# First layer's tokens and memory scaled as rows, and the samples' branches combined in four strips of 256 columns

## The chip, the cores and the metric

The kernel runs on one core of one Trainium2 chip. The metric is device time in microseconds (us) from the start of the program to its end, the median of several runs. The core has five engines that run their own instruction lists: TensorE (PE, with its weight loads shown apart as PEld), VectorE (DVE), ScalarE (ACT), GpSimd (POOL) and SyncE (SP). They wait for one another and for transfers on semaphores. An engine runs its list strictly in order, so an instruction that waits holds up all that stands behind it on that engine.

## What is computed

One step of a decoder trunk with two layers, for a prompt of 256 tokens and for 8 samples of one token each; both share all weights. Everything is float32. Cut to what matters here:

```python
u = rmsnorm(x, norm_mix[i])                         # x * rsqrt(mean(x*x) + eps) * g
mk, mv = rmsnorm(mem, norm_mem[i]) @ w_mem_kv[i]     # memory keys and values, 256 rows
# layer 0: mLSTM heads of u @ w_in_a (a gate block first), beside attention to mk, mv
# layer 1: sparse attention; for every sample and head three branches of the past:
s_c = q @ k_cmp ;  o_c = softmax(s_c) @ v_cmp        # compressed past, 127 rows
o_s = softmax(q @ k_sel) @ v_sel                     # 16 chosen blocks of 64 rows
o_w = softmax(q @ k_win) @ v_win                     # window of 512 rows
h   = gate_c * o_c + gate_s * o_s + gate_w * o_w
x  += concat(h, mem_attention(...)) @ w_out[i]
# then a dense SwiGLU (layer 0), top-2-of-8 experts (layer 1), and a final rmsnorm
```

## The kernel before, in words

All engines' programs are written out by hand, in one order, with semaphores between them. Names that the steps below use:

**Start of layer 0.** SP loads a first part of the constants (identity, ones), the prompt's rows `xin` (256 x 1024, in two blocks of 128 partitions), the samples' rows `xsin` (8 x 1024), the memory rows `min_`, the rows of all norm gains and the convolution weights (`grow`, `cwrow`, `hgrow`), the rest of the constants, and then the weights chunk by chunk into a ring of three slots (`gxa` the gate block, `mkv0` the memory's key and value weights, `q0`, ...). PE turns `xin` and `xsin` into columns with transposes (DVE copies them to `xT`), then the memory (ACT copies to `memT` and squares to `mem_sq`), then the gain rows. Sums of squares over the model width are matmuls with a matrix of ones (`norm(0, NT)` for the tokens, eight more for the memory); DVE adds eps and takes the reciprocal, ACT the root (`root`), and DVE scales `xT` to `uT` with gain and root, and `memT` to `mem_u_a` in two passes. PE then computes the gates of the mLSTM from `gxa` (8 columns of weights against 256 tokens, twice, and the samples), the memory queries `xq`, and the memory's keys and values (`mem_project`, whose two outputs DVE copies out with `mem_rows_dve`). Then the loop over 16 head blocks of q and k begins (`a_part`, `qk_mm`).

POOL waits until the last row transpose of the start (`set_mm` 17) and then loads the samples' states `n0` and `m0` and the gate biases (`ld_gb`). DVE waits for `ld_gb` before it takes the gates out of PSUM, forms log-forget values with ACT, then the low parts of `uT` and of the first three weight blocks (`ua_l`, `low_weights`), and only then the memory's keys and values. The first block of the q/k loop on PE waits for those.

**The samples' attention in layer 1.** A loop over the samples b = 0 to 7. For each, PE turns the past keys (`turn`, ten groups of four transposes, ACT copies them back), computes the scores of sample b + 1 (`scores_s`), turns the weights (`turn_weights_s`) and multiplies them with the values (`vals`), 32 partitions for each of four groups of keys; DVE copies the result to `o4[b]` and prepares the scores (`softmax_s`), ACT takes exponentials (`weights`). SP loads the past of sample b + 1 and the window of sample b when `vals(b - 2)` is done. The four groups of keys of one sample have their own maxima and sums; `factors` on DVE works them out for many samples at once, PE turns them (`cm_b0`, `cm_b`), DVE spreads them (`fmat`), and `combine` on PE multiplies `o4[b]` (as 128 x 128 weights) with 6 columns of factors, for two halves j of the heads, two branches and each sample. `combine` runs for samples 0 to 5 after `scores_s(7)` (`EARLY = 6`) and for 6 and 7 at the end. The compressed branch is turned (`compressed_turn`) and multiplied (`compressed_values`) in the same end part, and DVE adds both into `mixT`, for which the output projection (`wob0`, first chunk of `w_out`) waits. SP loads `wob1` and `wob2` after `vals(6)`, and `wob0`, whose slot holds the compressed values, after `compressed_values`; the first expert weights come behind these.

**After it.** The output projection, the router and eleven blocks of experts follow, each gated by what came before it.

PE's program at the end of an iteration of the sample loop:

```python
if b == EARLY:
    pe.wait_ge(*done("cm_g0"))
    pe.wait_ge(S("o_s"), EARLY)
    for j in range(2):
        combine(j, kvS[0:EARLY], fnew_0, range(EARLY), fmat_0)
    compressed_turn()
```

## Time and profile before

| | us |
|---|---|
| time, median of 3 runs | 1881.78 (1879.88 to 1882.52) |
| span of the profiled execution | 1883.3 |
| TensorE busy | 1778.7 (94% of the span) |
| VectorE busy | 1330.4 (71%) |
| ScalarE busy | 925.6 (49%) |
| GpSimd busy | 78.6 (4%) |

The span runs from the first to the last instruction of the profiled execution. It is 1.5 us above the median of the runs and 0.8 us above the highest; no other time of that execution is shown. TensorE is busy nearly all the time, and the chain that ended last runs through it for 75% of the span. Busy does not mean fast: TensorE's clock has two levels, 2.4 and 1.2 GHz, and the column PEclk (1.00 or 0.50) says which was granted. The trace starts with no entry for it, so the 1.00 of the first microseconds says nothing.

### The profile page before, as it was taken

To read this page: it belongs to the slowest core of one execution; us is meant where nothing else is said; L and a number is where in the kernel's file an instruction comes from. 1 tells how busy PE (TensorE), PEld (TensorE's weight loads), DVE (VectorE), ACT (ScalarE), POOL (GpSimd) and SP (SyncE) were. 2 spreads that over 40 slices of the span, in tenths; PEclk is the share of its full clock that TensorE was granted. 3 is DMA by queue.
4 is the path that set the end of the run, shared out by engine and by line. 5 is a ranking of instruction groups with operands and counts; after the bars stand their busy time and mean duration, and the time that the engine had idled before them with its cause. 6 is when DMAs were issued, how large, how long until landed. Compare 5 with 4: busy or idle time off the path is not lost.

```text
span 1883.3 us, 29037 instructions
## 1 busy us (share of the span) xinstructions
PE 1778.7 (94%) x10616; PEld 1449.7 (77%) x10616; DVE 1330.4 (71%) x1812; ACT 925.6 (49%) x1271; POOL 78.6 (4%) x107
## 2 busy tenths in 40 slices
PE   8999988999999799999988888999999999999998
PEld 5775667999877578877655676888888888888774
DVE  4764877877465567768542365898888888888866
ACT  3333211000033246766455234777777878787553
POOL 0100010000100100000000001000000000000020
PEclk9999979999999789989889787999999999999999
DMA  5546455775661343333869355999999999999890
GB/s 199 197 156 164 105 126 183 262 265 157 190 224 45 140 135 110 115 108 117 287 235 362 124 190 186 359 389 383 371 366 385 390 365 367 378 397 367 302 317 25
DMA packets 191917, 449.47 MB, mean 239 GB/s; under 512 B 12115, under 2 KB 77903, under 8 KB 190426
## 3 DMA queue, kind: packets, MB, share of 16 engines
q1 hardware_dynamic: 183042, 405.31, 60.7%
q0 software_dynamic: 8768, 42.76, 7.1%
q8 instruction: 64, 1.05, 0.2%
q14 instruction: 43, 0.35, 0.1%
HBM read 433.40 MB, written 29.38 MB: 246 GB/s over the span
## 4 chain that ended last, share of the span: by engine, by line
PE 75%; DVE 5%; issue 3%; ACT 2%; DMA 1%; SPq 1%; DVEq 0%; ACTq 0%
PE bank L2810 67%; PE bank L2813 7%; ACT arena L3393 1%; SPq L2664 1%; DMA arena<-in_cache_nsa 1%; DVE arena L1791 1%; DMA ring<-in_cache_nsa 0%; DMA ring<-in_w_moe_gu 0%; ACT ring L3393 0%; DVE ring L2331 0%; DVE uT L3086 0%; DVE rtmp L3082 0%; DVE uT L1791 0%; DVE arena L945 0%; DVE arena L1729 0%
## 5 line engine op out<-in xcount | busy, mean ns | idle before, releaser
L2810 PE MATMUL bank<-arena_r 128*128 128x448 f32 (+3 forms) x3450 | 836.2, 350 | 11.4 <-DVE uT_r L3364 4.6
L2810 PEld LDWEIGHTS bank<-arena_r 128*128 128x128 f32 (+1 forms) x3450 | 619.7, 187 | 79.4 <-issue 18.5
L3393 ACT ACTIVATE arena_r<-ring 128x1792 fp32r<-128x1792 f32 (+3 forms) x232 | 370.4, 1613 | 200.8 <-PE bank L2810 190.6
L2130 DVE TENSOR_TENSOR ring_r<-ring,arena_r 128x1792 fp32r<-128x1792 f32 (+1 forms) x198 | 400.0, 2050 | 58.3 <-ACT arena_r L3393 57.1
L3393 ACT ACTIVATE arena<-bank 64x256 f32<-64x256 f32 (+11 forms) x416 | 176.0, 432 | 309.6 <-PE bank L2810 165.9
L2810 PE MATMUL bank<-arena 128*128 128x256 f32 (+16 forms) x1486 | 254.0, 365 | 7.4 <-ACT arena L3393 4.0
L2810 PE MATMUL bank<-ring_r,arena_r 128*128 128x448 f32 (+1 forms) x770 | 225.9, 374 | 0.0
L2810 PEld LDWEIGHTS bank<-arena 128*128 128x128 f32 (+9 forms) x1486 | 163.9, 165 | 68.5 <-issue 42.7
L2810 PE MATMUL bank<-arena_r,ring_r 128*128 128x264 f32 (+1 forms) x704 | 202.0, 287 | 0.0
L2130 DVE TENSOR_TENSOR arena_r<-arena,arena_r 128x1792 fp32r<-128x1792 f32 (+1 forms) x66 | 126.9, 1936 | 55.6 <-ACT arena_r L3393 54.2
L2810 PEld LDWEIGHTS bank<-ring_r,arena_r 128*128 128x128 f32 x770 | 144.7, 188 | 19.9
L2813 PE MATMUL bank<-consts_sb,arena 128*128 128x128 f32 (+6 forms) x740 | 121.8, 292 | 35.1 <-ACT arena L3393 10.6
L2813 PEld LDWEIGHTS bank<-consts_sb,arena 128*128 128x128 f32 (+6 forms) x740 | 88.1, 145 | 69.5 <-issue 28.9
L2810 PEld LDWEIGHTS bank<-arena_r,ring_r 128*128 128x128 f32 (+1 forms) x704 | 130.9, 186 | 0.0
L3393 ACT ACTIVATE arena_r<-arena 128x1792 fp32r<-128x1792 f32 (+2 forms) x67 | 108.1, 1631 | 44.1 <-PE bank L2810 30.7
L2813 PE MATMUL bank<-consts_sb,ring 128*128 128x128 f32 (+1 forms) x648 | 108.7, 297 | 11.9 <-DMA ring<-in_cache_nsa 3.1
L3393 ACT ACT_TABLE_LOAD x52 | 66.7, 1283 | 102.7 <-DVE rtmp L3082 84.9
L2810 PE MATMUL bank<-uT_r,arena_r 128*128 128x264 f32 x384 | 110.5, 288 | 0.0
L2813 PEld LDWEIGHTS bank<-consts_sb,ring 128*128 128x128 f32 (+1 forms) x648 | 80.9, 154 | 37.2 <-issue 10.4
L1791 DVE COPY arena<-bank 64x256 f32<-64x256 f32 x168 | 71.6, 426 | 44.8 <-PE bank L2813 26.6
L760 DVE TENSOR_TENSOR ring_r<-ring,arena_r 128x2048 fp32r<-128x2048 f32 (+1 forms) x30 | 75.2, 2506 | 1.0
L2810 PEld LDWEIGHTS bank<-uT_r,arena_r 128*128 128x128 f32 x384 | 72.9, 190 | 0.0
(468 smaller groups left out, 1714.2 us busy)
## 6 DMA issues: line engine op xcount, KB each, us to landing
ring<-in_w_moe_gu SPq DMA_DIRECT2D x132, 896.0 KB, 6.7
ring<-in_w_moe_d SPq DMA_DIRECT2D x55, 1024.0 KB, 6.9
ring<-in_cache_nsa SPq DMA_DIRECT2D x176, 256.0 KB, 4.4
arena<-in_w_moe_gu SPq DMA_DIRECT2D x44, 896.0 KB, 6.7
ring<-in_w_ffn_gu SPq DMA_DIRECT2D x22, 1024.0 KB, 7.7
arena<-in_cache_nsa SPq DMA_DIRECT2D x80, 256.0 KB, 5.9
ring<-in_w_in_a SPq DMA_DIRECT2D x8, 1536.0 KB, 8.4
ring<-in_w_ffn_d SPq DMA_DIRECT2D x8, 1408.0 KB, 7.7
```

What stands on the lines that cost most here:

```text
L760: link(V.tensor_tensor(low, value, high, ALU.subtract), signal)
L1791: link(V.tensor_copy(*piece(t, 1, r)), "xe1", r == 1)
L2130: V.tensor_tensor(unit_low(c), unit_slot(c), unit_high(c), ALU.subtract).then_inc(S("m_sp"), 1)
L2664: sp.dma_start(past_row(b, l), page_rows(number, 1)).then_inc(S(f"ld_g{b % 3}"), 16)
L2810: return nc.tensor.matmul(out, lhsT, rhs, start=first, stop=last, **kw_)
L2813: return nc.tensor.transpose(out, in_, ident[0:n, 0:n])
L3393: return nc.scalar.activation(out, in_, fn, **kw_)
```

## The change

Two parts that don't touch each other.

**Start.** The sums of squares are no longer taken from columns with matmuls, but from rows: ACT squares `xin`, `xsin` and later `min_` and sums along the row (`accum_out`), DVE and ACT form three (later two) columns of 1/rms, and DVE scales the rows themselves (`xn`, `xsn`). PE transposes the raw rows (for `xT`, which is still needed as the residual) and then, a second time, the scaled rows; taking these out of PSUM, ACT and DVE in turn apply the gain and give `uT`. The memory's columns are not scaled by 1/rms at all: its keys and values are, as rows, when they leave PSUM. The gate matmuls write two strips of one bank, and the memory's transposes 2 to 7 stand between them. The gains' and the convolution's rows are loaded by POOL instead of SP, the rest of the constants after the first three weight chunks, and POOL's loads of `n0`, `m0` and the gate biases now wait for the convolution rows' transpose (`cr_mm`, which stands between the two halves of `xq`) and for the memory's squares (`m_ss`).

**Samples.** `EARLY` is 4. The output of the combination has the 12 heads (32 partitions a sample) as rows and 256 columns, so one bank holds four samples in four strips: factors are the weights (12 columns), `o4[b]` is what moves (256 columns). The compressed branch is added in the same banks. The first four samples are combined at b = 5, the compressed turn moves to b = 4; at the end remain the second half, one copy by DVE, two transposes a half (`turn_sum`) and four copies into `mixT`. SP waits for `wob0`'s slot before it loads `wob1` and `wob2`.

```diff
+            for k in range(KT):                       # PE, start
+                if k == 3:
+                    pe.wait_ge(*done("gn_ev"))
+                if k >= 4:
+                    pe.wait_ge(*u_ready(k - 4))
+                turn_rows(bank[4 + k % 4], xn, xsn, slice(k * P, k * P + P)).then_inc(S("ut_mm"), 1)
-            norm(0, NT)
-            pe.wait_ge(*done("mt_ev", KT))
             for k in range(KT):
-                m = mm(bank[0][:, 0:NMEM], ones, mem_sq[:, k, :], k == 0, k == KT - 1)
-            m.then_inc(S("nrm_mm"), 1)
...
+                pe.wait_ge(*u_ready(k))
+                for g in range(2):
+                    mm(bank[2][32 * g:32 * g + MH, 0:TP], w[:, k, MH * g:MH * g + MH], uT[:, k, 0:TP], k == 0, k == KT - 1)
+                m = mm(bank[3][64:64 + TS, 0:2 * MH], uT[:, k, TP:NT], w[:, k, 0:2 * MH], k == 0, k == KT - 1)
+                if k >= 2:
+                    turn_memory(k)
...
+                if j == 0:
+                    tr(bank[6][0:MD, 64:128], cwrow, 64)
+                    tr(bank[6][0:MD, 128:136], hgrow, MH).then_inc(S("cr_mm"), 1)
...
-            pool.wait_ge(*done("set_mm", 17))
+            for row, name in ((0, "norm_mix"), (16, "norm_mem"), (32, "norm_ffn")):
+                load("ld_rows", grow[row:row + 16, :], I[name].rearrange("a (k p) -> (a k) p", p=P))
...
+            pool.wait_ge(*done("cr_mm"))
+            pool.wait_ge(*done("m_ss", 2))
             load("ld_st", n0, I["state_mlstm_n"][0])
...
-            def combine(j, rows, new, samples, factors):
+            def add_new(half, rows, new):
                 for br in range(2):
+                    mm(o_sum[half], new[:, br, :], rows[:, 3 + 2 * br, :], False, False)
+            def add_past(half, factors):
+                for br in range(2):
+                    for s in range(4):
+                        m = mm(o_sum[half][32 * s:32 * s + NQ, :], factors[:, br, s, :],
+                               o4[4 * half + s][:, 256 * br:256 * br + 256], False, br == 1)
...
-                if b == EARLY:
+                if b == EARLY + 1:
                     pe.wait_ge(*done("cm_g0"))
-                    pe.wait_ge(S("o_s"), EARLY)
-                    for j in range(2):
-                        combine(j, kvS[0:EARLY], fnew_0, range(EARLY), fmat_0)
-                    compressed_turn()
+                    compressed_values(0)
+                    add_new(0, kvS[0:EARLY], fnew_0)
+                    add_past(0, fmat_0).then_inc(S("cm_a0"), 1)
+                if b == EARLY + 2:
+                    compressed_values(1).then_inc(S("oc_mm"), 1)
```

How the instructions stand on two engines at the places that matter. First POOL at the start of the program, before (each line is one transfer, or `x2` of them; in brackets what it waits for; `turn_mm` counts PE's transposes, `copied` ACT's copies):

```order
L3522 DMA arena<-in_state_mlstm_n 8x768 [waits turn_mm]
L3522 DMA arena<-in_state_mlstm_m 8x8
L3522 DMA arena<-in_b_gate_a 8x1 x2
L3522 DMA arena<-in_b_gate_a 8x16
L3527 DMA out_mem_k_p<-mem_all 128x256 [waits mkv_ev]
```

and after:

```order
L3618 DMA arena<-in_norm_mix 16x128
L3618 DMA arena<-in_norm_mem 16x128
L3618 DMA arena<-in_norm_ffn 16x128
L3618 DMA arena<-in_norm_final 8x128
L3618 DMA arena<-in_conv_a 64x96
L3618 DMA arena<-in_head_norm_a 8x96
L3618 DMA arena<-in_state_mlstm_n 8x768 [waits copied,turn_mm]
L3618 DMA arena<-in_state_mlstm_m 8x8
L3618 DMA arena<-in_b_gate_a 8x1 x2
L3618 DMA arena<-in_b_gate_a 8x16
L3623 DMA out_mem_k_p<-mem_all 128x256 [waits mkv_ev]
```

Six row loads stand ahead of the state and bias loads, and these wait for a transpose that comes later in PE's list than the one before, and for ACT.

DVE, where it waits for those biases (`pool_in`), before:

```order
L3086 SCALAR_TENSOR_TENSOR uT<-xT,gain,rstd 128x264 [waits nrm_rs,nrm_rc]
L3086 SCALAR_TENSOR_TENSOR uT<-xT,gain,rstd 128x264 x7
L3101 TENSOR_SCALAR rtmp<-bank 128x256 [waits nrm_mm,once_dve]
L3102 RECIPROCAL rtmp<-rtmp 128x256 [waits dve]
L3104 TENSOR_TENSOR memT<-memT,rstd 128x2048 [waits nrm_rs,nrm_rc]
L3105 TENSOR_TENSOR arena<-memT,gain 128x2048 [waits nrm_out]
L3107 MEMSET arena 128x64 [waits mem_u]
L3108 MEMSET arena 128x8 [waits dve]
L3112 TENSOR_SCALAR arena<-bank,arena 8x256 [waits pool_in,proj_mm,dve]
```

and after:

```order
L3159 TENSOR_SCALAR arena<-arena,small 128x1024 [waits once_dve] x2
L3163 TENSOR_SCALAR uT<-bank,gain 128x264 [waits turn_mm,copied,once_dve]
L3163 TENSOR_SCALAR uT<-bank,gain 128x264 [waits turn_mm,once_dve] x3
L3166 TENSOR_SCALAR arena<-memT,gain 128x256 [waits copied,once_dve]
L3166 TENSOR_SCALAR arena<-memT,gain 128x256 [waits copied,dve] x7
L3169 TENSOR_SCALAR small<-small 128x2 [waits copied,mem_u]
L3170 RECIPROCAL small<-small 128x2 [waits dve]
L3172 MEMSET arena 128x64 [waits once_dve]
L3173 MEMSET arena 128x8 [waits dve]
L3177 TENSOR_SCALAR arena<-bank,arena 8x256 [waits pool_in,proj_mm,dve]
L3178 TENSOR_SCALAR arena<-bank,arena 8x256 [waits dve]
```

The reciprocals over 256 columns and the two passes over 2,048 are gone, and the wait for the biases stands at the same point of the list, ahead of everything that leads to the q/k loop.

PE from the scores of sample 7 to the output projection (`s_e` are the exponentials of sample 7, `once_dve` here the factors), before:

```order
L2810 MATMUL bank<-uT,arena 32x128 x7
L2810 MATMUL bank<-arena 128x36 [waits o_s,once_dve]
L2810 MATMUL bank<-arena 128x36
L2810 MATMUL bank<-arena 128x6 x6
L2810 MATMUL bank<-arena,memT 128x6 x4
L2810 MATMUL bank<-arena,mem_all 128x6 x2
L2810 MATMUL bank<-arena 128x36 x2
L2810 MATMUL bank<-arena 128x6 x6
L2810 MATMUL bank<-arena,memT 128x6 x4
L2810 MATMUL bank<-arena,mem_all 128x6 x2
L2813 MATMUL bank<-consts_sb,ring 127x12 x8
L2813 MATMUL bank<-consts_sb,arena 128x128 [waits pt_ev,s_e]
```

and after:

```order
L2835 MATMUL bank<-uT,arena 32x128 x7
L2835 MATMUL bank<-ring 32x256 x4
L2838 MATMUL bank<-consts_sb,arena 128x128 [waits pt_ev,s_e]
L2838 MATMUL bank<-consts_sb,arena 128x128 x4
...
L2835 MATMUL bank<-arena 128x256 x2
L2838 MATMUL bank<-consts_sb,rtmp 128x128 x2
L2835 MATMUL bank<-memT,arena 12x256 [waits once_act,once_dve]
L2835 MATMUL bank<-mem_all,arena 12x256 x3
L2835 MATMUL bank<-memT,arena 12x256
L2835 MATMUL bank<-mem_all,arena 12x256 x3
L2838 MATMUL bank<-consts_sb,rstd 128x128 [waits once_dve]
L2838 MATMUL bank<-consts_sb,rstd 128x128
```

Between the scores and the turn of sample 7's weights, 28 matmuls and 8 transposes have become 4 matmuls of 32 x 256; the combination of four samples stands one sample earlier, and that of the other four at the end.

## Rows read from the trace of the kernel before

**Rows 1.** Busy time by stretch: engines' busy us (instructions), PEclk, DMA share, GB/s

```profile
1050.00:1086.00 36.00, 34.17 (x264) 27.80 (x263) 14.19 (x41) 5.60 (x11) 0.00 (x0) 0.73 0.36 124
1300.00:1400.00 100.00, 100.00 (x489) 87.73 (x488) 87.17 (x60) 76.13 (x61) 0.00 (x0) 1.00 1.00 377
...
1088.00:1090.00 2.00, 2.00 (x6) 1.49 (x6) 1.93 (x3) 1.94 (x3) 0.00 (x0) 0.50 0.00 0
```

**Rows 2.** Timeline, end of sample loop: start, us, engine, line, operation [idle before <-releaser]

```profile
1052.41 1.93 PE L2810 MATMUL bank<-ring,arena 128*32 128x256 f32 x32
1057.22 2.06 PE L2810 MATMUL bank<-arena 6*128 6x36 f32 x16
1060.81 0.40 ACT L3393 ACTIVATE arena<-arena,small 128x128 f32<-128x128 f32 x1
...
1067.43 0.81 PE L2813 MATMUL bank<-consts_sb,ring 12*127 12x12 f32 x3
...
1069.23 1.33 PE L2813 MATMUL bank<-consts_sb,arena 128*128 128x128 f32 x5
1071.60 2.80 PE L2810 MATMUL bank<-arena 128*32 128x256 f32 x32 [0.18 <-DVE arena L2065]
1071.87 0.41 DVE L2097 TENSOR_REDUCE arena<-bank 8x64 f32<-8x256 f32 x1
1074.76 3.74 PE L2810 MATMUL bank<-ring 127*128 127x6 f32 x32
1076.64 0.35 DVE L2105 TENSOR_TENSOR arena<-arena,consts_sb 8x192 f32<-8x192 f32 x1
1083.97 0.84 DVE L2119 TENSOR_TENSOR arena<-bank,arena 64x32 f32<-64x32 f32 x4 [4.87 <-PE bank L2810]
1084.86 5.65 PE L2810 MATMUL bank<-arena,ring 128*128 128x264 f32 x12 [1.00 <-DVE arena L2119]
```

**Rows 3.** Timeline of the start

```profile
6.84 8.75 PE L2813 MATMUL bank<-consts_sb,arena 128*128 128x128 f32 x34 [6.84 <-DMA arena<-in_x_sample]
13.56 0.43 DVE L3098 COPY xT<-bank 128x264 f32<-128x264 f32 x1 [0.39 <-PE bank L2813]
18.22 8.98 PE L2810 MATMUL bank<-arena,consts_sb 128*128 128x264 f32 x32
26.19 1.28 ACT L3393 ACT_TABLE_LOAD   x1 [4.76 <-DVE rtmp L3082]
28.65 7.07 PE L2810 MATMUL bank<-uT,ring 128*8 128x256 f32 x32 [1.45 <-DVE uT L3086]
36.03 7.39 PE L2810 MATMUL bank<-uT,ring 128*128 128x264 f32 x32
39.17 0.47 DVE L3112 TENSOR_SCALAR arena<-bank,arena 8x256 f32<-8x256 f32 x1
43.53 0.43 DVE L3116 TENSOR_SCALAR mem_all<-bank 128x264 f32<-128x264 f32 x1 [3.19 <-PE bank L2810]
45.10 0.66 ACT L3393 ACTIVATE arena<-arena 8x256 f32<-8x256 f32 x2 [5.38 <-DVE arena L3123]
58.05 0.49 PE L2810 MATMUL bank<-arena_r 128*96 128x264 f32 x2 [0.90 <-DVE mem_all L783]
```

**Rows 4.** Timeline of the start, POOL

```profile
18.60 0.70 POOL L3522 DMA_DIRECT2D arena<-in_state_mlstm_n  x1 [18.14 <-PE bank L2813]
19.83 1.54 POOL L3522 DMA_DIRECT2D arena<-in_b_gate_a  x3
```

**Rows 5.** Transfers from 0 to 60 us: issuer, count, KB, us from issue to landing

```profile
arena<-in_b_gate_a POOLq DMA_DIRECT2D x1, 0.5 KB, 5.0
```

**Rows 6.** Groups of instructions, 43.2 to 57.5 us: count, busy us, mean ns

```profile
L2810 PE MATMUL bank<-ring,arena 128*128 128x512 f32 x32 | 13.9, 593 | 0.0
```

**Rows 7.** Groups of instructions by shape, DVE, whole span: count, busy us, mean ns

```profile
L3198 DVE TENSOR_SCALAR arena<-arena 96x2112 f32<-96x2112 f32 x1 | 1.3, 1256 | 0.0
```

**Rows 8.** Timeline, PE's first transpose of sample 7's past

```profile
1042.98 3.55 PE L2813 MATMUL bank<-consts_sb,arena 128*128 128x128 f32 x16 [3.65 <-DMA arena<-in_cache_nsa]
```

More of the change, by code:

```diff
@@ L406, in build @@
         mem_u_a = area(P, KT, NMEM)
-        mem_sq = mem_u_a
+        top[0] = late
+        xn = area(P, 2, D)
+        xsn = area(TS, D)
+        squares = area(P, D)
+        assert place() <= late + 16 * NT
+        sums, x_rs, m_rs = small[:, 400:405], small[:, 408:411], small[:, 411:413]
         def halves(*places):
@@ L2043, in softmax_s @@
                 link(V.tensor_reduce(mneg4[:, 1, b:b + 1], s_[:, 512:512 + P], AX.X, ALU.max, negate=True), "s_mx")
-            all_0 = [bank[5][0:EARLY, a:a + 256].rearrange("p (r c h) -> p r c h", r=2, c=4) for a in (0, 256)]
-            def factors(past, el, ls, fs, sums, new, gates):
-                link(V.memset(fs, 0.0))
-                link(V.tensor_tensor(el, past, sums, ALU.mult))
+            all_0 = [bank[5][0:EARLY, a:a + 256].rearrange("p (r c h) -> p r c h", r=2, c=4)[:, :, :, 0:NQ] for a in (0, 256)]
@@ L2051, in factors @@
+            def factors(ex, el, ls, fs, sums, gates, new, own, signal):
+                link(V.tensor_tensor(el, ex[:, :, 0:4, 0:NQ], sums, ALU.mult))
                 link(V.tensor_reduce(ls, el.rearrange("p r c h -> p r h c"), AX.X, ALU.add))
-                link(V.tensor_tensor(ls[:, :, 0:NQ], ls[:, :, 0:NQ], new, ALU.add))
+                link(V.tensor_tensor(ls, ls, ex[:, :, 4, 0:NQ], ALU.add))
                 link(V.reciprocal(ls, ls))
-                link(V.tensor_tensor(fs[:, :, 0:NQ], ls[:, :, 0:NQ], gates[:, NQ:3 * NQ].rearrange("p (r h) -> p r h", r=2), ALU.mult))
+                link(V.tensor_tensor(fs, ls, gates[:, NQ:3 * NQ].rearrange("p (r h) -> p r h", r=2), ALU.mult))
+                link(V.tensor_tensor(ex[:, :, :, 0:NQ], ex[:, :, :, 0:NQ], bc(fs, 2, 5), ALU.mult))
+                link(V.tensor_tensor(strips(new)[:, :, :, 0:NQ], bc(ex[:, :, 4, 0:NQ], 2, 4), bc(bc(own, 1, 2), 3, NQ), ALU.mult), signal)
@@ L2758, in _ @@
             assert first_late % RING == 1
-            for n in range(first_late):
+            for n in range(RING):
+                load(n)
+            sp.dma_start(consts[:, first:], I["consts"][:, first:]).then_inc(S("ld_tables"), 16)
+            for n in range(RING, first_late):
                 load(n)
@@ L2791, in _ @@
                     past(sp, b + 1)
+            sp.wait_ge(*done("oc_mm"))
+            load(first_late)
             sp.wait_ge(S("pv_mm"), TS - 1)
@@ L3407, in _, with sum_squares @@
-            root(0, NT)
-            root(1, NMEM)
-            act.wait_ge(*done("u0", KT))
+            act.wait_ge(*done("pre_s"))
+            link(f(small[:, 414:415], small[:, 415:416], ACT.Sqrt))
+            def sum_squares(rows, at, signal):
+                n = rows.shape[0]
+                link(f(squares[0:n, :], rows, ACT.Square, accum_out=sums[0:n, at:at + 1]), signal)
+            act.wait_ge(S("ld_x0"), 16)
+            sum_squares(xin[:, 0, :], 0, "x_ss")
+            act.wait_ge(S("ld_x1"), 32)
@@ new lines, in _ @@
+            memory_columns(0)
+            memory_columns(1)
+            for k in range(0, KT, 2):
+                act.wait_ge(*done("ut_mm", k + 1))
+                link(f(uT[:, k, :], bank[4 + k % 4][:, 0:NT], ACT.Copy, scale=gain[:, MIX0 * KT + k:MIX0 * KT + k + 1]), "u0a")
+            for k in range(2, KT):
+                memory_columns(k)
+            for i in range(2):
+                sum_squares(min_[:, i, :], 3 + i, "m_ss")
+            act.wait_ge(*done("m_rc"))
+            link(f(m_rs, m_rs, ACT.Sqrt), "m_root")
@@ L3410, in _ @@
+            act.wait_ge(*done("cr_mm"))
+            link(f(cw, bank[6][0:MD, 64:128], ACT.Copy))
+            link(f(hg, bank[6][0:MD, 128:136], ACT.Copy), "cw_ev")
+            act.wait_ge(*done("u0", 4))
             link(f(ua_h, uT[:, :, :], ACT.Copy), "ua_h")
```

335 lines of the change are left out of this document (177 added, 158 removed).

## The prediction
> **What bounds the kernel now.** I first read the table of busy time by stretch. In the expert blocks, which fill the last third, TensorE is busy 100% of each 100 us at full clock and the DMA engines are too [rows 1]; neither part of the change touches them. Every weight load there is released by a matmul of the block before, so a block that begins earlier also asks for its weights earlier: whatever the change gains or loses ahead of them should reach the end one for one. The stretch at the end of the sample loop stands out: TensorE is busy for 34.2 of 36.0 us, but at a mean clock of 0.73 and with the other engines and the DMA mostly idle [rows 1].
>
> The timeline of that stretch says why. The scores of sample 7 are done at 1057.2. TensorE then combines samples 0 to 5 and turns the compressed weights until 1069.2, while ACT had the exponentials of sample 7 ready at 1061.2. Only then come the turn of sample 7's weights (1069.23), its values (1071.60), the compressed values (1074.76), the last combination and, at 1084.86, the output projection [rows 2]. So about 8 us of it are work that could have been done earlier, standing ahead of work that was ready.
>
> Then the timeline of the start. The rows are there at 6.84, DVE has copied the last raw columns at 14.0, but the first gate matmul starts at 28.65, after 32 instructions of sums, a table load and a root. From there TensorE runs without a gap through gates, queries and the memory's keys and values to 57. Yet the q/k loop, which starts at 58.05, waits for DVE [rows 3]: DVE's chain (biases, log-forget, low parts, then the memory's outputs) ends at the same time as TensorE. Two chains of equal length meet there, and shortening one alone gains nothing. DVE's chain hangs on the gate biases: POOL's requests run from 18.6 to 21.4, the last beginning near 20.9 [rows 4], and land 5.0 us later [rows 5], so at 25.9, far ahead of DVE's 39.17 [rows 3].
>
> **The change, start.** Removed from TensorE's path: the sums, reciprocal, table load and root between 18.2 and 28.65. Raw transposes, and DVE's copies of them, stay: 14.0. DVE then scales rows three times over 1,024 columns; 2,112 columns took 1.256 us [rows 7], so 0.61 each, 2.0 with gaps: 16.1. TensorE transposes the scaled rows, 24 instructions; the 34 of the start took 8.75 us [rows 3], 0.257 each, so 6.2 us: 22.4. (At the other clock level at best half, 3.1.) ACT's squares (their rows are in by 6.84) and the gain column lie beside the raw transposes; if that cover were gone, each microsecond would count here.
>
> Gates: the 16 matmuls over 256 columns were 32 instructions in 7.07 us, 0.22 each [rows 3]; in four strips 32 such took 1.93 us, 0.06 each [rows 2]. For two strips I take the middle, 0.11, so 3.5 us, and 12 memory transposes between them at 0.257, 3.1 us; with some of it at half clock 7.2. The bounds are 5.0 (transposes at half the price) and 10.2 (no overlap of strips). Gates end at 29.6. Half of the queries is 3.7 [rows 3] and two transposes 0.5: `cr_mm` at 33.8. The memory's two squares on ACT start right after the gates and would have to take over 4 us to be later.
>
> This is what POOL now waits for. From its first request to the landing of the last bias it took 7.3 us before (18.60 to 25.9), so the biases land at 41.2. TensorE goes on: queries to 37.5, keys and values 13.9 us [rows 6] to 51.4, 6 us earlier than before. But on DVE everything is queued behind the biases: two extractions of 0.47, two small operations, and what took from 43.53 to 45.10 [rows 3], 2.9 us in all, so ACT's exponentials start at 44.1 instead of 45.10. From there to the q/k loop it is the same list, 12.95 us: 57.1 instead of 58.05, a gain of 1.0, not of 6. TensorE now stands idle for 5.7 us ahead of the loop. After an idle time of 3.65 us its transposes took 0.22 each [rows 8], and 4 us after the start at 1084.86 the clock was still 0.50 [rows 1]; the loop is TensorE's own work, so I add 2.0 us for some 4 us at half speed (bounds 0 and 2.7). **Start: 1.0 us longer.** Fast bound: 3.1 less for transposes and 2.2 less for gates, -4.3. Slow bound: 3.0 more for gates and 2.7 for the clock, +4.7.
>
> **The change, samples.** The turn of sample 7's weights no longer has the combination ahead of it, only 8 instructions of four strips, 0.5 us, beside ACT's exponentials. It starts when ACT is done, 1061.4 instead of 1069.23: -7.8. Turn and values as before (2.4 and 3.2 us): 1067.0. On DVE the factors took from 1071.87 to 1077.0 [rows 2]; shifted, and without the copy of the compressed weights, they start at 1063.8. Their operations now run over 96 or 120 numbers a partition instead of 256; I take 3.6 us instead of 5.1 (bounds 3.0 and 5.1): 1067.4. Then TensorE: the turn of the factors 0.5, the new rows (4 instructions of full width, 0.22 each) 0.9, the first half's two transposes 0.5, 16 strip instructions 1.0, in all 2.9 (at half clock 5.8): 1070.3. A copy of 256 columns by DVE, 0.43 as for 264 [rows 3], two transposes 0.5, four copies as before 0.84 [rows 2], and five hand-overs of about 0.18, as before the values [rows 2]: 1073.0 for the output projection. **-11.9 us**, between -13.3 and -7.1. The copy of `o4[7]` moves from DVE to ACT, which is idle there.
>
> What pays for it earlier: at b = 4 eight transposes of the compressed weights stand ahead of `vals(4)`, on which SP's request for sample 7's past hangs. They took 0.27 each [rows 2], at full clock half: 1.1 us. At b = 5 the first half is combined: 8 + 16 strip instructions and 4 full ones, 2.4 us, but there TensorE waited 3.65 us for the past of sample 7 [rows 8], which covers it. I charge 0.5 (0 to 1.1). SP asks for `wob0` 20 us earlier and for `wob1` and `wob2` some 3 us later. These three and the two expert loads behind them are 4.7 MB, at 377 GB/s [rows 1] 12.5 us from 1057.8, so by 1070.3: hidden, but by 3 us only.
>
> **Sum.** -11.9 + 0.5 + 1.0 = -10.4. The profiled execution has a span of 1883.3; it becomes 1872.9. It stood 1.5 above the median, and from the median of 1881.8 the forecast is **1871.4**.
>
> **Rivals.** (A) The start gains too. If transposes and gates run at their fast bounds, `cr_mm` comes 5.3 us earlier and the biases no longer cost what the rest gained: start -4.3, sum -15.7, **1866.1**. For it speaks that sums and root are really gone; against, that the 34 transposes of the start were slow all through [rows 3].
>
> (B) The two strips gain nothing because whole-width transposes stand between them: gates 10.2, `cr_mm` 3 us later, start +4.0, sum -7.4, **1874.4**. The rows show strips only in long uninterrupted runs [rows 2]. The Trainium skill (TensorEngine Tiling (Array Packing), Key Properties) says that a change of tiling mode, not merely of tile, drains TensorE; by it the gates would lie at this price. No run here has shown that alternation yet.
>
> (C) The tail is slow: DVE's chain keeps its 5.1 us and TensorE, idle in bits, is at half clock: -7.1 + 0.5 + 1.0 = -5.6, **1876.2**. For it: the clock was 0.73 there before.
>
> (D) Slower than before, through the gains' rows. SP's stream of weights fills the DMA engines until about 26 us, and the six row loads now come from POOL beside it. PE stops at the turn of the gains until all six are in. At 5 us after the request they are there by 10, before PE needs them at 13; they cost nothing until about 15.6 and then each microsecond in full. If they were served only when the stream has drained and landed 5.0 later, at 31, that is +15.5: **1887**. It decides against the change from a landing at about 26. Against it: POOL's bias load landed in 5.0 us in the midst of the same stream [rows 5].
>
> **How the numbers follow.** Forecast 0.53, A 0.20, B 0.13, C 0.08, D 0.03, and 0.03 that two slow cases meet. A measurement of this kernel can tell about 0.2%, 3.8 us, from no change. Faster by more than that (under 1878.0): the forecast, A, B and most of C, 0.90. Within it: the rest of C and two slow cases, 0.06. Slower: 0.04, D and what I have not seen. The range from 1865.5 to 1877.0 holds the forecast with its bounds, B, nearly all of A and most of C.
>
> **What would show it.** Start: PE's first gate matmul near 22.4, `cr_mm` near 33.8, POOL's bias loads near 34, DVE's extraction of the gates near 41 right behind a wait for that transfer, an idle gap of 4 to 7 us on TensorE ahead of the q/k loop, and that loop at 56 to 59 with a clock of 0.50 at first. Samples: the turn of sample 7's weights released by ACT, 4 to 5 us after the scores, the output projection 14.4 to 20.6 us after the end of the scores instead of 27.7. Blocks of experts of unchanged length. The forecast is wrong if the biases are no longer what DVE waits for, if sample 7's past lands over 2 us later, or if the projection waits for `wob0`.

## The result, and the profile after

| | before | after |
|---|---|---|
| time, median of 4 runs | 1882.15 us (1879.88 to 1884.68) | 1858.95 us (1856.51 to 1864.81) |
| span of the profiled execution | 1883.3 | 1856.6 |
| mean granted clock of that execution | 0.954 | 0.964 |

The ratio is 0.9883, with a 95% interval from 0.9866 to 0.9900: 23 us faster by the medians. The forecast was 10.4 us faster, 1871.4 us with a range from 1865.5 to 1877.0, so the time lies below the range. Two later series gave 0.9886 (0.9871 to 0.9901) and 0.9883 (0.9862 to 0.9904); the first one was no exception.

First the start. This is the timeline of the changed kernel; its lines answer to those of [rows 3] and [rows 4].

```profile
13.49 0.43 DVE L3147 COPY xT<-bank 128x264 f32<-128x264 f32 x1 [0.39 <-PE bank L2838]
13.76 0.22 ACT L3462 ACTIVATE gain<-bank 128x56 f32<-128x56 f32 x1 [1.59 <-PE bank L2838]
14.73 1.54 DVE L3159 TENSOR_SCALAR arena<-arena,small 128x1024 f32<-128x1024 f32 x2
16.33 6.63 PE L2838 MATMUL bank<-consts_sb,arena 128*128 128x128 f32 x24 [1.63 <-DVE arena L3159]
30.61 3.73 PE L2835 MATMUL bank<-uT,ring 128*128 128x264 f32 x16
34.27 0.40 PE L2838 MATMUL bank<-consts_sb,arena 64*96 64x64 f32 x2
35.94 1.48 POOL L3618 DMA_DIRECT2D arena<-in_b_gate_a  x3
38.60 0.47 DVE L3177 TENSOR_SCALAR arena<-bank,arena 8x256 f32<-8x256 f32 x1 [4.18 <-DMA arena<-in_b_gate_a]
41.59 0.66 ACT L3462 ACTIVATE arena<-arena 8x256 f32<-8x256 f32 x2 [0.76 <-DVE arena L3190]
54.58 0.49 PE L2835 MATMUL bank<-arena_r 128*96 128x264 f32 x2 [2.43 <-DVE mem_all L792]
```

Rows are scaled by 16.27 (16.1 forecast), turned by 22.9 (22.4), the gates are done at 30.6 (29.6), `cr_mm` at 34.7 (33.8). The gate biases were what DVE waited for, as forecast; but they were there at 38.6, not at 41.2, since a transfer landed in 1.6 us where [rows 5] had 5.0. The list of transfers of the changed kernel, 30 to 60 us:

```profile
arena<-in_b_gate_a POOLq DMA_DIRECT2D x1, 0.5 KB, 1.6
```

The busy time by stretch around POOL's requests, whose last two numbers are the busy share of the DMA engines and GB/s, in the changed kernel:

```profile
34.00:36.00 2.00, 2.00 (x10) 1.48 (x9) 0.27 (x3) 1.38 (x4) 1.04 (x3) 1.00 0.00 0
```

and in the kernel before:

```profile
20.00:22.00 2.00, 2.00 (x6) 1.49 (x6) 0.00 (x0) 1.30 (x5) 1.37 (x3) 0.50 1.04 379
```

So the q/k loop starts at 54.58 instead of 58.05. Then the end of the sample loop, beside [rows 2]:

```profile
1048.47 0.62 PE L2835 MATMUL bank<-uT,arena 128*32 128x128 f32 x16
1052.93 0.19 ACT L3462 ACTIVATION_READ_ACCUMULATOR arena<-arena,small 128x1 f32 x1
1053.16 1.02 PE L2838 MATMUL bank<-consts_sb,arena 128*128 128x128 f32 x5 [3.64 <-ACT arena L3462]
1055.23 2.75 PE L2835 MATMUL bank<-arena 128*32 128x256 f32 x32 [0.18 <-DVE arena L2108]
1057.81 0.60 PE L2835 MATMUL bank<-uT,arena 128*32 128x256 f32 x8
1058.29 0.24 DVE L2084 TENSOR_TENSOR arena<-arena,consts_sb 8x96 f32<-8x96 f32 x1
1061.33 0.42 DVE L2142 COPY rstd<-bank 128x256 f32<-128x256 f32 x1 [2.09 <-PE bank L2835]
1062.35 0.82 DVE L2095 COPY arena<-bank 64x32 f32<-64x32 f32 x4 [0.60 <-PE bank L2838]
1063.23 2.94 PE L2835 MATMUL bank<-arena,ring 128*128 128x264 f32 x12 [0.98 <-DVE arena L2095]
```

The last scores end at 1049.1. The turn of the weights is released by ACT 4.1 us later (4.2 forecast), values end at 1058.4, DVE's factors at 1058.5, and the projection follows at 1063.23: 14.1 us behind the scores instead of 27.6. The busy time by stretch, to be held against [rows 1], shows this stretch, a part of the experts and the projection's start:

```profile
1036.00:1063.00 27.00, 19.76 (x200) 11.20 (x200) 9.68 (x28) 9.49 (x20) 0.00 (x0) 0.94 0.53 182
1276.00:1376.00 100.00, 100.00 (x489) 87.53 (x488) 86.43 (x58) 76.70 (x62) 0.00 (x0) 1.00 1.01 376
1065.00:1067.00 2.00, 2.00 (x11) 1.71 (x10) 1.43 (x1) 1.94 (x3) 0.00 (x0) 1.00 0.04 14
```

TensorE enters the projection at full clock (1.00 where [rows 1] had 0.50). Its first 80 matmuls are one piece of the chain that ended last (start, us, what). Before:

```profile
1084.86 15.98 PE bank L2810 x80
```

and after:

```profile
1063.23 13.22 PE bank L2835 x80
```

The experts are what they were.

One trace of each does not carry a balance, because TensorE's clock falls at other places from one execution to the next (below). With the traces of the unchanged kernels among the experiments there are four of each. The table has their means, with lowest and highest; every stretch begins where the one above it ends, and "projection" is its first matmul:

| stretch, us | before | after | difference | forecast |
|---|---|---|---|---|
| start to q/k loop | 57.0 (56.5 to 58.1) | 55.1 (54.6 to 55.5) | -1.9 | -1.0 |
| to the 36 matmuls ahead of the samples (919.38 in the first trace) | 860.6 (858.4 to 861.4) | 862.3 (856.7 to 866.6) | +1.7 | +2.0 |
| to the end of sample 7's scores | 136.4 (135.3 to 137.9) | 133.8 (132.1 to 135.0) | -2.6 | +0.5 |
| to the projection | 28.0 (26.3 to 29.0) | 14.6 (14.1 to 15.0) | -13.4 | -11.9 |
| projection to the first expert block | 69.5 (69.3 to 69.8) | 66.1 (64.8 to 67.1) | -3.4 | 0 |
| expert blocks | 704.1 | 704.1 | 0.0 | 0 |
| spans of the four | 1880.2 | 1860.7 | -19.6 | -10.4 |

The 24.6 us behind the expert blocks, the same in all eight traces, are not in a row of their own.

### The profile page after: what moved, and what is told of

Its sections match the earlier page's. It is cut to its first block, busy times and chain, and to the rows that moved or that the text cites. A ratio compares the mean times of both kernels' runs of the same rounds, so it can differ in the third digit from the quotient of the medians.

```text
span 1856.6 us, 28954 instructions
## 1 busy us (share of the span) xinstructions
PE 1749.3 (94%) x10556; PEld 1418.6 (76%) x10556; DVE 1321.9 (71%) x1818; ACT 929.4 (50%) x1278; POOL 79.9 (4%) x113
## 4 chain that ended last, share of the span: by engine, by line
PE 74%; DVE 5%; issue 3%; ACT 2%; DMA 1%; SPq 1%; DVEq 0%; ACTq 0%
PE bank L2835 67%; PE bank L2838 7%; ACT arena L3462 1%; SPq L2691 1%; DMA arena<-in_cache_nsa 1%; DVE arena L1812 1%; DMA ring<-in_cache_nsa 0%; DMA ring<-in_w_moe_gu 0%; ACT ring L3462 0%; DVE ring L2355 0%; DVE uT L3132 0%; DVE rtmp L3128 0%; DVE uT L1812 0%; DVE arena L954 0%; DVE arena L1750 0%
## 5 line engine op out<-in xcount | busy, mean ns | idle before, releaser
L2835 PE MATMUL bank<-arena_r 128*128 128x448 f32 (+3 forms) x3450 | 835.8, 350 | 13.2 <-DVE uT_r L3433 4.6
L3462 ACT ACTIVATE arena<-bank 64x256 f32<-64x256 f32 (+12 forms) x408 | 173.2, 434 | 301.6 <-PE bank L2835 168.9
L2835 PE MATMUL bank<-arena 128*128 128x256 f32 (+19 forms) x1466 | 245.2, 361 | 7.0 <-ACT arena L3462 4.0
L2835 PEld LDWEIGHTS bank<-arena 128*128 128x128 f32 (+12 forms) x1466 | 156.0, 160 | 67.1 <-issue 42.6
L2154 DVE TENSOR_TENSOR arena_r<-arena,arena_r 128x1792 fp32r<-128x1792 f32 (+1 forms) x66 | 126.9, 1936 | 55.5 <-ACT arena_r L3462 54.1
L2838 PE MATMUL bank<-consts_sb,arena 128*128 128x128 f32 (+7 forms) x764 | 126.7, 290 | 35.3 <-ACT arena L3462 13.3
L2838 PEld LDWEIGHTS bank<-consts_sb,arena 128*128 128x128 f32 (+7 forms) x764 | 88.9, 143 | 76.1 <-issue 35.5
L2838 PEld LDWEIGHTS bank<-consts_sb,ring 128*128 128x128 f32 (+1 forms) x648 | 78.8, 150 | 37.6 <-issue 10.4
```

The lines of the kernel that those rows point to most:

```text
L2154: V.tensor_tensor(unit_low(c), unit_slot(c), unit_high(c), ALU.subtract).then_inc(S("m_sp"), 1)
L2835: return nc.tensor.matmul(out, lhsT, rhs, start=first, stop=last, **kw_)
L2838: return nc.tensor.transpose(out, in_, ident[0:n, 0:n])
L3462: return nc.scalar.activation(out, in_, fn, **kw_)
```

## The experiments

**Which part does it, and is a trace one of many?** The kernel before with only the start's lines of the diff; the kernel before with only the samples' lines; both kernels once more, without an edit.

> The kernel before with the first layer's start alone (rows scaled, gates in strips, gain rows by POOL). By the prediction's term the start is 1.0 us longer: the q/k loop at 59, the time 1883. By the terms read off the changed kernel's trace (biases landed in 1.6 us instead of 5.0, the loop at full clock) the loop starts near 54.6, 3.5 earlier, and if that is kept to the end the time is about 1878.5. By a third reading, that TensorE's granted clock falls at other places from one execution to the next, whatever the edit, the 3.5 us stand at the loop but the stretches behind it give or take several us: the loop at 54.6 and a time anywhere between 1874 and 1884.

> The kernel before with the samples' part alone (four strips of 256 columns, compressed weights turned at sample 4, first half combined at sample 5). By the prediction's terms -11.4 us: 1870.5. If the samples carry nearly all of what was measured, through the tail (14 us less from the end of sample 7's scores to the projection), a loop that is shorter rather than longer (about -2) and a projection and router at full clock (about -5), the time is 1860 to 1863 and the projection starts 13 to 14 us after the scores' end. If the 5 us behind the projection came only from where the clock happened to fall, the time is about 1865.

> The kernel before, unchanged, for a second trace. If the granted clock falls at places that the program alone sets, each stage lasts as long as in the first trace, within 0.5 us, the compression around 810 to 822 at half clock among them. If the places differ from one execution to the next, stages far from any edit differ by 1 to 5 us between the two traces of the same kernel.

> The changed kernel, unchanged, for a second trace. If the program sets where the clock falls, the dip near 166 to 180 is there again and the compression at 810 to 822 is at full clock again. If not, they differ, while the two edited stretches (the q/k loop at 54.6, 13.7 us from the end of sample 7's scores to the projection) read as before.

The start alone: 1882.15 us, ratio 0.9996 (0.9981 to 1.001), though its loop starts at 55.26. The samples alone: 1865.69 us, 0.9908 (0.9894 to 0.9922), some 17 us, with 15.3 us from scores to projection and the 80 matmuls in 13.25. So the samples carry most of the gain, and the start's lead at the loop is not in the time of the whole kernel; the term of +1.0 lies inside its interval. Two expectations missed. With the samples alone the projection was to start 13 to 14 us behind the scores, and the sample loop was to be shorter; but from the 36 matmuls to the end of sample 7's scores that trace took 139.1 us, where the kernel before has 135.3 to 137.9, the start alone 134.6 and both parts 132.1 to 135.0. Against the mean with both parts that is 5.3 us more, about what the samples alone lack of the 22 us; it is one trace.

The kernel before, repeated, had the clock at half in the compression ahead of the samples again, and its stretches to the q/k loop and from the scores to the projection differed by 1.0 and 1.4 us from the first trace. The repeated changed kernel had a span of 1865.7 instead of 1856.6, its edited stretches being the same within 1 us. What differs is the clock, mean 0.958 instead of 0.964. The plainest place is that compression, which no edit touches. Busy time by stretch, kernel before, first trace:

```profile
811.00:821.00 10.00, 10.00 (x25) 6.08 (x25) 4.71 (x11) 3.58 (x11) 0.00 (x0) 0.51 0.01 2
```

and the same kernel's third trace:

```profile
811.00:821.00 10.00, 10.00 (x61) 7.61 (x60) 6.93 (x17) 6.19 (x18) 0.00 (x0) 1.00 0.01 2
```

Same program, same 10 us of busy TensorE, 25 instructions at half clock or 61 at full (those further on are shorter). It costs 4.9 us: the stage, from DVE's factor at 808.91 in the first trace to the 36 matmuls at 919.38, took 110.47 us against 105.59. It came in two of the four traces of either kernel: chance, not the change.

**The change again, and TensorE's waits filled.** The changed kernel unedited in five rounds, and with matmuls of constants (results unused) in two waits:

```diff
+                else:
+                    fill(6, bank[1][:, 256:512])
                 turn_weights_s(b)
...
             norm(2, NT)
+            fill(6, bank[2])
```

> The changed kernel, unchanged, timed in five rounds beside the kernel before. Its two traces so far have spans of 1856.6 and 1865.7, and differ by TensorE's granted clock (mean 0.964 and 0.958), not by the edited stretches. If that scatter is all, its runs fill the band from 1855 to 1868 and the median lies near 1862, 20 us under before; if the first result was typical, the median is 1859 again, 23 under.

> The changed kernel with six full matmuls of 256 columns each (about 2.8 us, results unused) put into two waits of TensorE: the 3.6 us ahead of the turn of sample 7's weights, and the 3.5 us between the sums of the last norm and the router's matmuls. If the half clock behind those waits costs what the traces show (values of sample 7 in 3.64 instead of 2.75 us; the router's 48 matmuls in 7.46, the 12 matmuls behind the ranking in 9.3 to 10.6), the time falls by 3 to 8 us against the changed kernel. If the granted clock there does not hang on what TensorE did in the wait, nothing changes, or the fillers cost up to 5 us where they run at half clock themselves.

The changed kernel: 1862.9 us, 0.9886. With the waits filled: 1862.0 us, 0.9891, no difference where 3 to 8 us had been expected. Yet the first filler did what it should. Timeline of the filled kernel:

```profile
1055.89 2.86 PE L2843 MATMUL bank<-consts_sb 128*128 128x256 f32 x12
1059.60 0.77 PE L2846 MATMUL bank<-consts_sb,arena 128*128 128x128 f32 x5 [0.85 <-ACT arena L3470]
1061.40 1.93 PE L2843 MATMUL bank<-arena 128*32 128x256 f32 x32 [0.60 <-DVE arena L2116]
1064.77 0.29 PE L2846 MATMUL bank<-consts_sb,arena 8*128 8x8 f32 x2 [1.00 <-DVE arena L2092]
```

The values of sample 7 take 1.93 us, in all three traces with this filler, where the four of the changed kernel have 2.31 to 3.56; but now TensorE waits 1.0 us for DVE's factors, and scores to projection is 13.9 instead of 14.6. The filler ahead of the router changed nothing: half clock there came again.

**The chain of the biases.** POOL's requests held back until the queries are through:

```diff
             pool.wait_ge(*done("m_ss", 2))
+            pool.wait_ge(*done("g_mm", 3))
             load("ld_st", n0, I["state_mlstm_n"][0])
```

> The changed kernel with POOL's five requests (states and gate biases) held until the queries' second half is through TensorE, 3.3 to 3.6 us later than now (from 34.96 to about 38.5). If DVE's chain behind the biases is what the q/k loop waits for, as the prediction had it, the loop starts 3.3 to 3.6 us later, at 57.9 to 59 instead of 54.6 to 55.5, after an idle time of TensorE of 5.8 us instead of 2.4; and by the prediction's term the loop then runs at half clock for some 4 us. By the rival, that the idle time does not lower the clock there, its first matmuls take 0.12 each as now.

The loop started at 62.05, later than either theory had it. Timeline:

```profile
40.38 1.49 POOL L3618 DMA_DIRECT2D arena<-in_b_gate_a  x3
46.06 0.47 DVE L3177 TENSOR_SCALAR arena<-bank,arena 8x256 f32<-8x256 f32 x1 [11.27 <-DMA arena<-in_b_gate_a]
62.05 0.75 PE L2835 MATMUL bank<-arena_r 128*96 128x264 f32 x2 [9.53 <-DVE mem_all L792]
```

transfers of that stretch:

```profile
arena<-in_b_gate_a POOLq DMA_DIRECT2D x1, 0.5 KB, 4.6
```

and busy time behind it:

```profile
62.00:68.00 6.00, 5.95 (x28) 5.95 (x29) 0.85 (x2) 0.00 (x0) 2.20 (x4) 0.53 0.26 90
```

Requests 4.4 us later than in the first trace of the changed kernel (40.38 against 35.94), and 3.0 more to land: the same queries' end that releases POOL here also releases SP's next weights, so the small transfers go out beside a full stream again, as in [rows 5]. The sum, 7.4, is what the loop lost (7.5). That settles the chain, and the landing time as the wrong number in it. The loop then ran at half clock, as forecast for an idle TensorE. The one execution took 1866.1 us, which lies within what the changed kernel's executions take (1856 to 1868), so it doesn't show what 7.5 us at the loop cost at the end.

**Do strips and transposes disturb each other?** (rival B)

```diff
-                if k >= 2:
-                    turn_memory(k)
+            for k in range(2, KT):
+                turn_memory(k)
```

> The changed kernel with the 12 transposes of the memory behind the gates instead of between their strips. If the alternation of two-strip matmuls and full-width transposes costs a drain each time, gates and transposes together, 7.7 us now, fall to about 5.5 (the gates as in an unbroken run, plus 12 transposes at 0.22). If it costs nothing, they stay at 7 to 8 us.

Timeline, first strip and last transposes:

```profile
23.44 0.60 PE L2835 MATMUL bank<-uT,ring 128*8 128x256 f32 x2
30.21 1.83 PE L2838 MATMUL bank<-consts_sb,arena 128*128 128x128 f32 x8 [0.32 <-ACT memT L3462]
31.88 3.73 PE L2835 MATMUL bank<-uT,ring 128*128 128x264 f32 x16
```

Apart they take 8.4 us (23.44 to 31.88), of which 0.32 are a wait for ACT's copies; interleaved 7.7 (22.90 to 30.61). A drain at each change was to bring the kernel with both apart down to 5.5. So alternating shows no cost; rival B falls.

**Place or strips?** The samples' part makes two changes at once. Strips with the old place:

```diff
-                if b == EARLY:
-                    compressed_turn()
...
+                if b == TS - 2:
+                    compressed_turn()
+                    pe.wait_ge(*done("pct_ev"))
+                    pe.wait_ge(*done("cm_g0"))
+                    compressed_values(0)
...
```

and, on the kernel before, an early place with the narrow matmuls, for five samples, so that three instead of two are left for the end:

```diff
-        EARLY = 6
+        EARLY = 5
...
+                if b == 4:
+                    compressed_turn()
```

> The changed kernel with the eight transposes of the compressed weights, the compressed values and the whole combination of samples 0 to 3 put back where the old kernel had its combination: behind the scores of sample 7, ahead of the turn of its weights; the four strips are kept. From the end of sample 7's scores to the projection it was 27.7 us before and is 13.7 to 14.6 now. By the prediction, which put 7.8 of its 11.9 us down to the place, these come back: 21 to 22.5 us, and a time near 1869. By the rival, that what stood there was long because it was narrow and at half clock, the same work in strips takes about 5 us, of which 3.6 lie beside ACT's exponentials: 15.5 to 17.5 us, and a time near 1864.

> The kernel before with the place changed and the strips left out: compressed weights turned at sample 4, samples 0 to 4 combined (narrow, 6 columns a matmul) at the end of sample 5's turn, three samples instead of two left for the end. By the prediction the place is worth 7.8 us, less about 0.7 for the third sample: the stretch from the scores' end to the projection falls from 27.7 to about 20.5; the sample loop takes on some 10 us of narrow matmuls, of which 2 to 3.6 us lie in the wait for the next sample's past, so the time is about what it was, 1880 to 1884. By the rival (narrow work at half clock is what costs) the loop is 6 to 10 us longer and the projection still starts at half clock: 1882 to 1888.

Strips in the old place: 1868.16 us, 0.9913 (0.9890 to 0.9935); scores to projection 19.3 us, between the 21 to 22.5 that followed from the prediction and the 15.5 to 17.5 of its rival, with a time near the prediction's 1869. Timeline:

```profile
1050.27 0.62 PE L2832 MATMUL bank<-uT,arena 128*32 128x128 f32 x16
1053.82 0.71 PE L2832 MATMUL bank<-ring 127*32 127x256 f32 x8 [1.95 <-DVE ring L2122]
1054.45 2.62 PE L2832 MATMUL bank<-arena 4*128 4x256 f32 x7
1059.14 1.33 PE L2835 MATMUL bank<-consts_sb,arena 128*128 128x128 f32 x5
1070.22 5.16 PE L2832 MATMUL bank<-arena,ring 128*128 128x264 f32 x12 [0.98 <-DVE arena L2091]
```

What stands ahead of the turn takes 8.2 us from the scores' end (1050.9), 1.95 of it a wait for DVE's copy; 4.1 of the 8.2 lie beside ACT's exponentials anyway.

Narrow matmuls in the early place: 1885.2 us, 1.0006 (0.9995 to 1.0018), no gain:

```profile
1043.93 2.69 PE L2815 MATMUL bank<-arena 5*128 5x30 f32 x16 [0.96 <-DVE arena L2042]
1046.48 1.85 PE L2815 MATMUL bank<-arena,memT 128*128 128x6 f32 x8
1048.26 3.72 PE L2815 MATMUL bank<-arena 5*128 5x30 f32 x16
1051.83 1.85 PE L2815 MATMUL bank<-arena,memT 128*128 128x6 f32 x8
1071.31 0.77 PE L2818 MATMUL bank<-consts_sb,arena 128*128 128x128 f32 x5 [4.07 <-ACT arena L3398]
1090.47 2.13 PE L2815 MATMUL bank<-arena,ring 128*128 128x264 f32 x4 [1.00 <-DVE arena L2124]
```

The turn is released by ACT, as the place promises, and scores to projection falls to 23.2 us; but the samples ahead of it take 145.3 us instead of 136.4 (this is the slowest of ten executions), since the narrow combination is some 10 us long wherever it stands, and the projection starts at half clock (16.08 us).

**Narrow work in the wait.** 24 matmuls of 6 columns where the filler had six of 256, in the wait ahead of sample 7's weights alone.

```diff
+                for _ in range(n):
+                    mm(b_[:, 0:6], ident, consts[:, 0:6])
...
+                    fill(24, bank[1][:, 256:512])
```

> The changed kernel with 24 matmuls of 6 columns (results unused) in the 3.6 us wait ahead of the turn of sample 7's weights, where six of 256 columns left the values at 1.93 us and the clock full. If it is enough that TensorE is not idle, the values take 1.93 us again. If narrow work is followed by the fall that the old kernel shows from 1059 on, in the midst of its narrow combination, the values take 2.7 to 3.7 us, as with an idle engine.

Timeline:

```profile
1049.57 5.84 PE L2842 MATMUL bank<-consts_sb 128*128 128x6 f32 x48
1057.61 3.64 PE L2842 MATMUL bank<-arena 128*32 128x256 f32 x32 [0.18 <-DVE arena L2115]
```

Busy time at their end and behind them:

```profile
1054.00:1056.00 2.00, 2.00 (x14) 2.00 (x15) 0.00 (x0) 0.00 (x0) 0.00 (x0) 0.65 1.10 359
1056.00:1058.00 2.00, 1.82 (x11) 0.88 (x13) 1.27 (x4) 0.00 (x0) 0.00 (x0) 0.50 1.10 349
```

They took 5.84 us, 0.24 each, so they overran the wait by 2 us. TensorE was not idle, yet the clock fell to half at their end, and the values behind them took 3.64 us. It is one trace.

**A better version?** Gate biases in places of their own, asked for behind the gain rows, and the filler ahead of sample 7's weights; then the same once more beside the changed kernel, and two more traces of the kernel before.

```diff
-        gbias_p = area(MH, 2)
-        gbias_s = area(TS, 16)
+        gbias_p = small[0:MH, 440:442]
+        gbias_s = small[0:TS, 444:460]
```

> The changed kernel with two edits: the gate biases get places of their own and POOL asks for them right behind the gain rows, and six full matmuls fill the wait ahead of sample 7's weights. DVE then takes the gates at about 34.4 instead of 38.6 to 39.5; but ACT's table load ends near 40.8, so its exponentials start only 0.8 us earlier, and the q/k loop at 53.8 to 54.7 instead of 54.6 to 55.5. The values of sample 7 take 1.93 us instead of 2.7 to 3.6. In all 1 to 2.5 us less than the changed kernel; with the clock's scatter between executions that is 1859 to 1862 as a median.

> The kernel before, unchanged, for a third trace. If the falls of the clock outside the edited stretches belong to the program, the compression ahead of sample 0 takes 110.4 to 110.5 us again (it did in both traces so far), the stretch from there to sample 7's last turn 130 to 132, and the projection's first 80 matmuls 15.8 to 16.0. If they are chance, one of these is off by 2 to 5 us.

> The same for a fourth trace: 110.4 to 110.5, 130 to 132 and 15.8 to 16.0 us if the program sets them, 105.5 for the compression in about every second trace if chance does.

> The changed kernel, unchanged, in five rounds on the chip and in the hour of the next one. So far its nine executions have a mean of 1862 us at a mean clock of 0.961 (before: 1883 at 0.955). If the clock's share belongs to the change, the mean clock is 0.960 to 0.962 again and the median 1861 to 1864; if it was chance, the clock goes to 0.956 and the median to 1870 to 1873, which is the prediction's 10.4 us and no more.

> The kernel with early biases and the filled wait again, beside the changed kernel on the same chip. If its first result (1859.8 against 1862.9 in another call) was more than scatter, its median is 2 to 4 us under that of the changed kernel here; the two edits themselves are worth 1 to 2.5 us by their stretches. If it was scatter, the two medians are within 1.5 us.

The first series gave 1859.77 us (0.9866, 0.9844 to 0.9888), the second 1864.06 (0.9902, 0.9885 to 0.9919) beside 1858.39 for the changed kernel (0.9883). Its stretches are shorter as expected (loop at 54.3 and 54.0, scores to projection 13.9 both times), about 1.7 us, but no time of the whole kernel shows it. The second median is 5.7 us above that of the changed kernel beside it, where a gain was to give 2 to 4 us less and scatter a difference of up to 1.5: neither came. No version beats the changed kernel measurably. The traces of the kernel before: compression 105.59 and 105.58, so chance; from the 36 matmuls to sample 7's last turn 129.7 and 129.3 us where 130 to 132 was expected; the 80 matmuls 15.83 and 15.66. The changed kernel's five rounds show the clock's share: 1856.3 and 1856.4 us at a mean of 0.966, 1865.5 at 0.958. Its clock did not go back to 0.956 (0.963 on the mean), so what the higher clock gives came with the change; the median lies below the 1861 to 1864 expected.

## Why the prediction was wrong

The sign was right, and so were the waits that it named at the loop and ahead of sample 7's weights; the sum was 9 us short in the traces. The step that failed most is a term put at nothing: the sum passes from the projection's start to the experts as if the stretch between them kept its length. The runs showed -3.4 us there, 2.6 of them because the projection no longer starts at half clock. Besides, the landing of the biases (5.0 us, measured 1.6) was mis-sized, and the sample loop came out at -2.6 against +0.5. By the steps:

- **Start, chain.** "The biases land at 41.2" failed: they landed at 38.6. I carried 5.0 us over from [rows 5], where the DMA engines were full, to a place where they stood idle; there it is 1.6. The delayed requests showed both, 1.6 and 4.6. The Trainium skill (DMA: Bandwidth & Descriptors, Latency and other measured facts) says that a lighter load on the memory makes a transfer's fixed cost smaller; the rows agree, 1.6 us against 4.6 and 5.0. Everything else in the chain held within 0.2 us from there on: 3.0 us from the biases to ACT's exponentials (2.9), 13.0 from those to the loop (12.95).
- **Start, clock.** "+2.0" for half clock in the q/k loop: the idle gap was 2.4 us, not 5.7, and the loop's first two matmuls took 0.49 us in the first and fourth trace and 0.76 in the two others. From the loop to the samples it was +1.7 on the mean, with a scatter of 10 us. The start as a whole is about 0, as the run with it alone has it; that this is near +1.0 is luck, as a lead at the loop of 1.9 instead of 1.0 and the scatter behind it cancel.
- **Rivals of the start.** A came in part (loop 3.5 us earlier in the first trace), by another road: not faster gates but a faster transfer. B fell: gates 7.7 us (7.2 forecast), and less than with the transposes apart. Two strips cost 5.8 us for 32 instructions in the unbroken run, 0.18 each and not 0.11 (the middle of 0.22 and 0.06 would have been 0.14), the transposes 0.22 instead of 0.257. By the Trainium skill (TensorEngine Tiling (Array Packing), Key Properties) a change of tiling mode drains TensorE; no cost of it showed here, with 7.7 us interleaved against 8.4 apart. D didn't come: the gain column was there at 13.76.
- **Samples, tail.** -11.9 became -13.4. Turn 4.1 us behind the scores (4.2), from the end of the values to the projection 4.8 us (6.0): DVE's factors took 3.3 us instead of 3.6, so C fell, and from DVE's copy to the projection it was 1.9 us (2.7). The place does for the turn what was forecast: in an early place with narrow matmuls it also came 4.1 us behind the scores, against 11.9 before and 8.2 with strips in the old place. But that work is not free where it then stands: narrow, it cost 8.9 us in the loop, and with three samples left for the end the part behind the turn took 19.2 us instead of 15.6. So place alone gains nothing (1.0006), strips alone 16 us (0.9913), both 22. The narrow combination was long because its matmuls are narrow and because the clock fell in the midst of them; moving it only moves that, and only as strips is it short enough that a wait hides it: the wait for sample 7's past is 0.69 us where [rows 8] had 3.65.
- **Samples, loop.** +0.5 became -2.6, but not by the samples' part, which took 139.1 us alone. All 12 traces with the new start, the start alone among them, lie between 132.1 and 135.1 us, the four of the kernel before and the samples alone between 135.3 and 139.1; the narrow combination in the early place has 145.3. Some 2 us of the gain lie ahead of the first scores (34.5 to 35.5 us to their end in the changed kernel, 36.6 to 37.2 before), with fewer falls of the clock from 925 to 960. Why the clock falls less there with the new start was not settled. The eight transposes that the loop took on cost 1.05 us, as forecast (1.1), though their 0.27 each was read from a line with three of the eight; all eight had taken 1.87 us.
- **One for one to the end.** From the expert blocks on this held: 704.1 in both. It failed between projection and experts, a stretch that my sum passed over: -3.4, of which 2.6 are the projection's first 80 matmuls at full clock (13.22 in all four traces; 15.66 to 15.98 before). Wherever the narrow combination was left in (before, start alone, moved) it is 15.7 to 16.1, with strips 13.2 in ten traces, 14.9 in one, and 15.4 with strips in the old place. I had [rows 1] with 0.50 at that very place and did not ask whether it would stay.
- **Range.** It was narrower than its own bounds. The start's fast bound of -4.3 kept the +2.0 for the clock, whose own bound was 0; with that, -13.3 for the tail and 0 for the loop the bounds reach 1862.2 us, not 1865.5.

None of the three signs of being wrong came: DVE still waited for the biases, sample 7's past came no later, and the projection waited for DVE, 0.98 us, not for `wob0`. A sign at the projection's clock would have been the one to ask for.

So of 9 us missed some 3 are in the loop, 3.4 between projection and experts, 1.5 in the tail and 1 in the start. All 14 executions of the changed kernel have a mean of 1861.5 us, the 39 of the kernel before beside them 1882.7: 21.2 us, 1.6 more than the traces, which is within the scatter that the clock makes.

## What to carry to other kernels

A price read under load (a small transfer beside a full weight stream) holds only under that load: ask what the queue will hold at the new place. Where a stretch at half clock is shortened or taken out, price the stretch behind it at both clock levels, as it may begin in another state. And when an edit both moves work and changes its form, reckon each alone: here the form made the place affordable.

## What the runs showed of the hardware

- The granted clock can fall at other places from one execution of a kernel to the next: the same untouched stage at 0.51 or 1.00 for some 10 us, 4.9 us of time, in two of four traces of either kernel. Executions of the changed kernel lie between 1856 us (mean clock 0.966) and 1868 us (0.958).
- In one trace the clock fell while 24 matmuls of 6 columns kept TensorE busy (0.65 in a stretch of 2.00 us with 2.00 busy) and was 0.50 behind them. Behind an idle wait of 3.64 us in the same place the values took 2.31 to 3.56 us, behind six matmuls of 256 columns 1.93 in three traces.
- A 0.5 KB transfer landed in 1.6 us with the DMA engines idle (share 0.00) and in 4.6 to 5.0 beside a stream (0.91 to 1.07).
- Two-strip matmuls with full-width transposes between them took 7.7 us, apart 8.4.
